# The product and recurrence stage of a hybrid encoder step on one core: two attention chunks in flight, fused level halves, two level banks, a table of steps

### Which function is being tuned?

```python
def hgrn_block(S, q, k, v, logf):                   # 4 heads, 128 x 128 state each
    b = jnp.cumsum(logf, axis=1)
    o_inter = jnp.einsum('blhk,bhkv->blhv', q * jnp.exp(b), S)
    decay = jnp.exp(jnp.where(causal, b[:, :, None] - b[:, None, :], -jnp.inf))
    A = jnp.einsum('btshk,bthk->btsh', decay * k[:, None], q)
    o_intra = jnp.einsum('btsh,bshv->bthv', A, v)
    b_last = b[:, -1]
    kd = k * jnp.exp(b_last[:, None] - b)
    S_new = jnp.exp(b_last)[..., None] * S + jnp.einsum('blhk,blhv->bhkv', kd, v)
    return S_new, o_inter + o_intra
...
o = rmsnorm(o, a_norm) * jax.nn.silu(g)
u, new_buf = causal_dwconv(cg * xv, conv_buf, conv_w)    # bg, cg, xv: 512 columns each of h @ w_in
y_b = (bg * u) @ w_pb
```

### What was edited?

- The loops over turns are written out, for all engines. The two halves of a level (decay_in and decay_out; q and k) lie side by side, so that one ScalarE exponential, one VectorE update and one VectorE multiply of 128x512 take the place of two of 128x256 each; q of a chunk is loaded into a buffer beside k by a fourth transfer. The exponentials, the decayed q and k, are fused likewise.
- The level products alternate between two PSUM banks (they shared one); the ring of the product tiles goes from four banks to three. The diagonal goes to the readout's bank.
- VectorE and ScalarE begin chunk c+1 before the last level, the state update and the norm of chunk c; TensorE has the mean of squares of chunk c-1 among the first levels of c.
- TensorE's steps are placed by a table RUNS, one row of 13 places for each chunk. 
- The high half of a weight tile is made on ScalarE (it was on GpSimd); the zeroing of decay_out goes from VectorE to GpSimd.

```diff
         rec = ExitStack()
         HW = H * P
-        R = sb(rec, "decay_in", [P, 2, HW])
-        Kc = sb(rec, "k_chunk", [P, 2, HW])
+        RL = sb(rec, "decays", [P, 2, 2, HW])
+        KQ = sb(rec, "k_q_chunk", [P, 2, 2, HW])
         Vc = sb(rec, "v_chunk", [P, 2, HW])
-        L = sb(rec, "decay_out", [P, HW])
-        Er = sb(rec, "exp_in", [P, 2, HW // 2])
-        El = sb(rec, "exp_out", [P, 2, HW // 2])
-        Ql = sb(rec, "q_level", [P, 2, HW // 2])
-        Kl = sb(rec, "k_level", [P, 2, HW])
-        Qb = sb(rec, "q_decayed", [P, HW])
-        Kd = sb(rec, "k_decayed", [P, HW])
+        E = sb(rec, "exp_decays", [P, 2, 2, HW // 2])
+        KQl = sb(rec, "k_q_level", [P, 2, 2, HW])
+        KQd = sb(rec, "k_q_decayed", [P, 2, HW])
+        R, L, Kc = RL[:, :, 0, :], RL[:, 0, 1, :], KQ[:, :, 0, :]
+        El, Er, Kl, Ql = E[:, :, 0, :], E[:, :, 1, :], KQl[:, :, 0, :], KQl[:, :, 1, 0:HW // 2]
+        Kd, Qb = KQd[:, 0, :], KQd[:, 1, :]
...
-            ring = pb(ctx, "p_ring", [P, 4, 512])
+            ring = pb(ctx, "p_ring", [P, NG, 512])
+            pl_odd = pb(ctx, "p_levels_odd", [P, 512])
+            p_level = (pl[:, 0, :], pl_odd[:, 0:HW // 2])
...
+            def decays_of(c, l):
+
+                hh, at = 1 << l, c % 2 * 2 * HW
+                n = HW >> (l + 1)
+                moved = pair_view(RL[:, :, :, :], at + HW, hh - HW, [[2 * hh, n], [1, hh]])
+                ends = pair_view(RL[:, :, :, :], at + 2 * hh - 1, -hh, [[2 * hh, n], [0, hh]])
+                return moved, ends
...
+                    def load_prompt_chunk(c):
+                        if c >= 2:
+                            hold(sp, "p_fin", c - 1)
+                            hold(sp, "p_state", H * (c - 1))
+                            hold(sp, "p_vT", c - 1)
+                        s, tok = c % 2, tokens(c)
+                        for dst, src in ((RL[:, s, 0, :], kfv_scratch[1, :, :, tok]), (KQ[:, s, 0, :], kfv_scratch[0, :, :, tok]),
+                                         (KQ[:, s, 1, :], Q[:, :, tok]), (Vc[:, s, :], kfv_scratch[2, :, :, tok])):
+                            sp.dma_start(heads(dst), src).then_inc(sem(f"p_in{s}"), 16)
...
-                    with pool.Fori(0, TURNS // 2, 1) as i:
-                        for q in range(2, 8):
-                            ws.split(pool, *slot(i, q), KD)
+                    def no_decay(c):
+                        if c >= 2:
+                            pool.wait_ge(sem("p_fin"), c - 1)
+                        pool.memset(RL[:, c % 2, 1, :], 0.0).then_inc(sem("p_L0"), 1)
+
+                    def low(q):
+                        ws.low(pool, *slot(q), width(q))
+
+                    no_decay(0)
+                    no_decay(1)
...
+                    def exponential(c, l):
+                        n = c * L7 + l
+                        if l == 0:
+                            loaded(act, c)
+                            act.wait_ge(sem("p_L0"), c + 1)
+                        else:
+                            act.wait_ge(sem("p_upd"), n)
+                        if n >= 2:
+                            act.wait_ge(sem("p_prod"), n - 1)
+                        act.activation(E[:, n % 2].rearrange("p a (n t) -> p a n t", t=1 << l), decays_of(c, l)[0], ACT.Exp) \
+                            .then_inc(sem("p_ex"), 1)
+
+                    def final_decays(c):
+                        act.wait_ge(sem("p_upd"), c * L7 + L7)
+                        act.activation(whole_decays(c), whole_decays(c), ACT.Exp).then_inc(sem("p_exf"), 1)
...
+                    exponential(0, 0)
+                    for c in range(CHUNKS):
+                        j, first = c // 2, c % 2 == 0
+                        if c:
+                            final_decays(c - 1)
+                        exponential(c, 1)
+                        if c:
+                            kd_out(c - 1)
+                        if first and c:
+                            high(3 * j + 1)
+                        exponential(c, 2)
+                        if c:
+                            squares(c - 1)
+                        v_out(c)
+                        if first:
+                            c_out(j, 0)
+                        exponential(c, 3)
+                        if c:
+                            rsqrt(c - 1)
+                        if first:
+                            c_out(j, 1)
+                        exponential(c, 4)
+                        if not first:
+                            high(3 * j + 3)
+                        exponential(c, 5)
+                        if first:
+                            c_out(j, 2)
+                        exponential(c, 6)
+                        if first:
+                            high(3 * j + 2)
+                        if c + 1 < CHUNKS:
+                            exponential(c + 1, 0)
+                    final_decays(CHUNKS - 1)
+                    kd_out(CHUNKS - 1)
+                    squares(CHUNKS - 1)
+                    rsqrt(CHUNKS - 1)
...
+                    def update(c, l):
+                        moved, ends = decays_of(c, l)
+                        dve.wait_ge(sem("p_ex"), c * L7 + l + 1)
+                        dve.tensor_tensor(moved, moved, ends, ALU.add).then_inc(sem("p_upd"), 1)
+
+                    def operands(c, l):
+                        n = c * L7 + l
+                        if n >= 2:
+                            dve.wait_ge(sem("p_lev"), n - 1)
+                        if l == 0:
+                            loaded(dve, c)
+                        dve.tensor_tensor(level_of(KQl[:, :, :, :], n % 2 * 2 * HW, l),
+                                          E[:, n % 2].rearrange("p a (n t) -> p a n t", t=1 << l),
+                                          level_of(KQ[:, :, :, :], c % 2 * 2 * HW, l), ALU.mult).then_inc(sem("p_prod"), 1)
...
+                    def take(c, l):
+                        n = c * L7 + l
+                        dve.wait_ge(sem("p_lev"), n + 1)
...
+                        dve.copy_predicated(out, mask, p_level[n % 2].rearrange("p (h n t) -> p h n t", h=H, t=hh)) \
+                            .then_inc(sem("p_taken"), 1)
+
+                    def decayed(c):
+                        dve.wait_ge(sem("p_exf"), c + 1)
+                        if c:
+                            dve.wait_ge(sem("p_on"), c)
+                            dve.wait_ge(sem("p_ms"), c)
+                        dve.tensor_tensor(KQd[:, :, :], whole_decays(c), KQ[:, c % 2], ALU.mult).then_inc(sem("p_fin"), 1)
...
+                    link(dve.memset(U[:, 0:2], 0.0))
+                    for c in range(CHUNKS):
+                        j, first, last = c // 2, c % 2 == 0, c == CHUNKS - 1
+                        update(c, 0)
+                        if c:
+                            take(c - 1, L7 - 1)
+                        operands(c, 0)
+                        update(c, 1)
+                        operands(c, 1)
+                        if first and c:
+                            b_out(j - 1, 1)
+                        update(c, 2)
+                        if c:
+                            state(c - 1)
+                        operands(c, 2)
+                        take(c, 0)
+                        if not first:
+                            history_in(j)
+                            conv_in(j, 0)
+                        update(c, 3)
+                        operands(c, 3)
+                        take(c, 1)
+                        if c:
+                            normed(c - 1)
+                        if first and c:
+                            b_out(j - 1, 2)
+                        elif not first and not last:
+                            conv_in(j, 1)
+                        update(c, 4)
+                        operands(c, 4)
+                        take(c, 2)
+                        if last:
+                            conv_in(j, 1)
+                        elif not first:
+                            conv_in(j, 2)
+                            conv[0]()
+                        update(c, 5)
+                        operands(c, 5)
+                        take(c, 3)
+                        if not first and not last:
+                            for n in (1, 3, 4):
+                                conv[n]()
+                        update(c, 6)
+                        operands(c, 6)
+                        take(c, 4)
+                        take_diagonal(c)
+                        if not first and not last:
+                            for n in (2, 5):
+                                conv[n]()
+                            histories(j)
+                            b_out(j, 0)
+                        take(c, 5)
+                        decayed(c)
...
+                    RUNS = ((5, 6, 6, 7, 7, 9, 10, 11, 12, 13, 14, 15, 15),
+                            (15, 15, 16, 17, 19, 20, 22, 23, 25, 26, 29, 30, 30),
```

(135 more changed lines are left out.)

201 lines of the change are left out of this document (101 added, 100 removed).

### What did one profiled run look like?

One profiled execution on the slowest core, in us unless ns is written; L12 is line 12 of the kernel. 1 busy time (PEld: TensorE's weight loads), 2 busy tenths in 40 slices (PEclk: granted clock), 3 DMA queues, 4 the chain that ended last, 5 costly groups with the idle time before them and its releaser, 6 DMA issues. The chain is left out here.

```text
span 1910.0 us, 25707 instructions
## 1 busy us (share of the span) xinstructions
PE 1785.5 (93%) x9865; PEld 1670.7 (87%) x9865; DVE 869.0 (45%) x1155; ACT 416.0 (22%) x648; POOL 551.5 (29%) x260
## 2 busy tenths in 40 slices
PE   4999898888888899999999999999999999999996
PEld 2898897887788899999878999999999999999994
DVE  5520244656566400222334565455455455454556
ACT  4342212222222311200144321120111111211203
POOL 1432411111011233243245142133132233231324
PEclk8899989999989999999999999999999999999998
DMA  9453323011210111211142320110110210201204
GB/s 363 147 210 133 132 71 89 28 40 33 63 39 6 39 33 49 77 49 34 37 135 88 100 67 23 55 55 14 63 44 22 66 44 22 66 12 55 88 22 159
DMA packets 141393, 137.05 MB, mean 72 GB/s; under 512 B 4515, under 2 KB 126610, under 8 KB 138258
## 3 DMA queue, kind: packets, MB, share of 16 engines
q1 hardware_dynamic: 138306, 124.40, 20.1%
q10 hardware_dynamic: 3024, 11.80, 1.6%
HBM read 116.99 MB, written 19.19 MB: 71 GB/s over the span
## 5 line engine op out<-in xcount | busy, mean ns | idle before, releaser
L184 PE MATMUL p_up<-h,wup_halves 128*128 128x384 f32 x3024 | 526.3, 334 | 0.7 <-POOL wup_halves L170 0.7
L184 PEld LDWEIGHTS p_up<-h,wup_halves 128*128 128x128 f32 x3024 | 524.7, 188 | 1.8 <-POOL wup_halves L170 1.0
L155 POOL TENSOR_TENSOR ws_halves<-ws_raw,ones 128x1024 fp32r<-128x1024 f32 (+1 forms) x60 | 101.5, 1692 | 664.2 <-PE p_ring L184 266.6
L1893 PE MATMUL p_down<-w_down_halves,mlp_hidden 128*128 128x512 f32 x1188 | 274.5, 391 | 6.4 <-DVE mlp_hidden L1763 3.4
L1893 PEld LDWEIGHTS p_down<-w_down_halves,mlp_hidden 128*128 128x128 f32 x1188 | 222.7, 189 | 55.6 <-DVE middle L1769 6.8
L170 POOL TENSOR_TENSOR wup_halves<-wup_raw,wup_halves 128x1024 fp32r<-128x1024 f32 x42 | 118.6, 2823 | 355.9 <-ACT wup_halves L165 355.9
L184 PE MATMUL p_mix<-h,ws_halves 128*128 128x384 f32 x1152 | 206.0, 338 | 10.4 <-SPq L123 6.6
L184 PEld LDWEIGHTS p_mix<-h,ws_halves 128*128 128x128 f32 x1152 | 203.5, 191 | 11.5 <-issue 11.5
L184 PE MATMUL p_ring<-h,ws_halves 128*128 128x384 f32 x864 | 190.0, 367 | 8.0 <-SPq L123 5.2
L1769 DVE TENSOR_TENSOR middle<-middle,p_down 128x512 f32<-128x512 f32 x180 | 123.1, 687 | 108.6 <-PE p_down L1893 105.8
L184 PEld LDWEIGHTS p_ring<-h,ws_halves 128*128 128x128 f32 x864 | 159.8, 203 | 12.0 <-issue 6.5
(11 more groups left out here) (230 smaller groups left out, 1754.0 us busy)
## 6 DMA issues: line engine op xcount, KB each, us to landing
wup_raw<-w_up SPq DMA_DIRECT2D x42, 512.0 KB, 3.8
w_ada_slice<-w_ada SPq DMA_DIRECT2D x16, 1024.0 KB, 7.5
ws_raw<-w_in SPq DMA_DIRECT2D x28, 512.0 KB, 5.5
w_down_raw<-w_down SPq DMA_DIRECT2D x11, 1024.0 KB, 5.9
w_ada_first<-w_ada SPq DMA_DIRECT2D x8, 1024.0 KB, 17.2
ws_raw<-w_bgate SPq DMA_DIRECT2D x16, 512.0 KB, 4.1
k_logf_v_scratch<-middle ACTq DMA_DIRECT2D x12, 576.0 KB, 2.9
x_after_mixer_scratch<-x_tile_mid SPq DMA_DIRECT2D x9, 512.0 KB, 2.6
```

The lines of the kernel that those rows point to most:

```text
L155: pool.tensor_tensor(hi, raw, ones[:, 0:1].unsqueeze(1).to_broadcast([P, k, P]), ALU.mult) \
L184: last = pe.matmul(out[:, 0:G], self.halves[:, s, a, kt * P:(kt + 1) * P], moving[:, b, kt, g * G:(g + 1) * G], start=(j == 0 and kt == 0) ...
L1893: last = pe.matmul(pdn[:, half, :], ff[:, a, f, t * P:(t + 1) * P], wd[:, b, f, half * HALF:(half + 1) * HALF], start=(j == 0 and f == 0), ...
```

### How fast was the old version?

| | |
|---|---|
| median of 3 runs | 1912.12 us |
| the profiled execution's own time | 1911.73 us |
| its span in the profile | 1910.0 us |
| busy PE (TensorE matmul) / PEld (weight load) | 1785.5 us (93%) / 1670.7 us (87%) |
| busy DVE / ACT / POOL | 869.0 us (45%) / 416.0 us (22%) / 551.5 us (29%) |
| stage of the change: first and last start of its product matmuls | 317.3 us / 632.0 us |
| granted TensorE clock: mean of the span | 0.971 |
| granted TensorE clock: each 80 us from 317 to 637 us | 0.94 |
| PE busy in the four stretches of 80 us from 317 to 637 us | 70.09, 66.15, 68.72, 65.16 us |
| DVE busy in the same four | 48.02, 49.94, 47.88, 49.96 us |

### What did the forecast say?

The prediction took TensorE to bound the stage, with only idle time and slow-clock stretches to gain: 34 us of idle and 8 us from fewer slow product runs, 1912 - 42 = 1870 us, range 1852 to 1890 us.

### Faster or slower?

The kernel now needs 3.7% less time.

The changed kernel takes 1840.84 us (median of 4 runs, 1839.17 to 1843.12) against 1912.56 us before, measured beside it (4 runs): 71.7 us less, ratio 0.9627, 95% interval [0.9611, 0.9644].

What follows compares the result with a forecast made beforehand.

Steps and rivals of the forecast that it cites:

- TensorE sets the end: In this stage TensorE is busy 270 of 320 us and all its work stays; only idle time and lower-clock stretches can go.
- Of 47.6 us idle, 34 go: TensorE's idle time before product runs, level products and readout: 34 us go; first load, last tail, a few misplaced steps stay.
- 8 us from fewer slow product runs: Product matmuls in the stage: 864 were busy 190.0 us, about 177 at 1.64 us a run; 8 us gain expected.
- The base of 1.64 us: Time of a run of 8 product matmuls later in a chunk, against 2.91 us after a wait of 3.92 us.
- Waits and clock were sized as two separate things: The sum for the stage took 34 us from TensorE's idle time and 8 us from fewer slow product runs.
- Fusing takes 20 us off VectorE: In each level two operations become one: some 20 of VectorE's 196 us go, plus 4 us zeroing, so it can stay ahead.
- ScalarE's high halves are added work off the path: The high halves added on ScalarE, like the fourth load, were taken to be off the path; no size given.
- A chunk's start is where the waits are: Waits for VectorE stand mostly at a chunk's start; running next first levels under the last tail should remove most.
- The strongest way to slower: In-order TensorE waits 0.7 us at each of the table's 104 places, 73 us instead of 47.6: about 1937 us; slower chance 0.04.

### Why was the prediction wrong?

The main cause of the 71.7 us is that TensorE, which does the same 1648 matmuls in the stage, no longer waits for VectorE in its own instruction order and so no longer loses its clock: its idle time in the stage fell from 52.5 to 6.4 us and its busy time from 270.1 to 245.5 us. The largest part, 41 us, needs the overlapped order of chunks and a table of places that fits it: with the chunks one after the other at the regular places of the kernel before, and all else of the change kept, the kernel took 1881.9 us. With the overlap and other regular places it took 1866.7 us, so 26 us are the uneven places under the overlap and 15 us what the overlap gives without them; uneven places in the serial order were not tried. The second level bank is a condition of it: with one bank under the overlap the kernel took 1888.9 us, because VectorE there copies a level out only after two further operations, while in the serial order one bank cost 3 us, which is within the scatter. The other 27 us come without overlap and second bank (1884.9 us): about 10 from the fused halves and 16 from what is left of the change when they are split again as well (1893.6 us), both known to several us only.

What is behind these 16 us can be read from the traces, though no run takes it apart. The kernel before has seven waits of TensorE of 3.5 to 4.1 us in mid-stage, 26 us in all, and behind each of them a stretch at half the clock, seven in all and none elsewhere from 337 to 637 us. Four of the waits, 3.51 us each, stand in the second chunk of a turn, where GpSimd makes the halves of a weight tile: beside it VectorE's two updates of the decays took 1.34 us and 2.44 us instead of 0.42 and 0.43, and the level product waited:

```profile
369.46 2.40 POOL L158 TENSOR_TENSOR ws_halves<-ws_raw,ws_halves 128x1024 fp32r<-128x1024 f32 x1
369.70 2.44 DVE L823 TENSOR_TENSOR decay_in<-decay_in 128x256 f32<-128x256 f32 x1
...
373.20 1.10 PE L891 MATMUL p_levels<-q_level,k_level 128*128 128x64 f32 x8 [3.51 <-DVE attention L809]
```

The change takes one of the two halves off GpSimd. The other three waits stand at the start of a turn. Ahead of one of them lies the end of a loop pass, which the written-out loops no longer have: TensorE stood 2.76 us and VectorE 3.97 us without a wait that the profile shows:

```profile
475.60 1.68 PE L184 MATMUL p_ring<-h,ws_halves 128*128 128x384 f32 x8 [2.76 <-issue]
...
481.22 0.48 DVE L790 MEMSET decay_out<- 128x512 f32 x1 [3.97 <-issue]
```

With the chunks in the old order, one bank and all operations split, the longest wait of TensorE between 337 and 609 us was 2.8 us, and one half-speed stretch was left there.

The prediction said 1870 us, 1852 to 1890; it was 1840.8. Point by point:

- *TensorE sets the end, its work stays, and only idle time and slow-clock stretches can be gained.* Right. Everything behind the stage took 1268.5 us against 1270.1.
- *Of 47.6 us idle, 34 go; some misplaced steps stay.* The direction was right, the size too small by 12 us. 46 us of the stage's 52.5 us went; no wait for VectorE was left, and what stayed is the barrier. The prediction's 47.6 us had 5.2 us from ahead of the stage in them, and left out 3.6 us of waits for the decayed k and for a transfer, and the barrier. The reserve of about a quarter for misplaced steps was a guess, from no row. A regular table did leave 18.6 us of waits for VectorE, so the guess described a table that is not fitted to VectorE's load; the one in the change is, with 10 to 12 product runs for an even chunk and 15 to 17 for the first three odd ones, which have VectorE's convolution beside them.
- *8 us from fewer slow product runs.* This is the term that failed most: busy time fell by 24.7 us. The sum looked at product matmuls alone, got 13 us from 190.0 less 177, and cut that to 8 for no stated reason. Two things were left out. The base of 1.64 us is a run standing by itself, while two runs with no step between them took 3.03 us; all 108 took 174.2 us. And the slow clock also slowed the attention's own steps: level products fell from 63.0 to 56.3 us. The trace of the stage before has 21.3 us of speed lost to the half clock (its mean clock, 0.93, says as much), 20.0 us of it in busy time, and the changed kernel still lost 2.8; the term should have been taken from there.
- *Waits and clock were sized as two separate things.* The second hangs on the first: with seven waits of 4.3 us put into the changed kernel it lost 49.2 us for 30.0 us of waiting, and the clock stood at half behind them; with seven of 1.4 us it lost 13.8 us for 9.6, and the clock stayed up. A removed wait of the long kind is worth about 1.6 times its length. This agrees with what the Trainium skill says in "TensorE: Matmul & The Clock Gate", Part 1, which has a full and a half rate of the array's clock and says that idleness takes it down to the half; the traces show 1.00 and 0.50, with 0.50 behind waits of 3.5 to 4.5 us.
- *Fusing takes 20 us off VectorE, zeroing 4 us more, so VectorE stays ahead.* The size was right (196.3 to 170.7 us busy, of which splitting the operations again gave back 19), the inference not needed: with all fused operations split again the changed kernel took 1842.5 us. VectorE has slack under the overlap either way.
- *ScalarE's high halves are added work off the path.* Off the path they are, but the other side of the move was missed: GpSimd had made them, and beside its work VectorE's update took 2.44 us instead of 0.43, four times with 3.51 us of waiting for TensorE.
- *A chunk's start is where the waits are, and the overlap takes them.* Of the 39.6 us of waits at levels and readout only 16.3 us, those for the first level's operands, stand at a chunk's start; 14.0 us are the four waits beside GpSimd, in the middle of a chunk. Nor did the start need the overlap: at a turn's start half of it was VectorE's own queue, three products with the conv output and the zeroing between the last q and the first level. With these out of the way, but no overlap, no fusing and one bank, the first level product came 3.3 us after q instead of 6.6, the half-speed stretch of this place was gone, and the kernel took 1893.6 us. Which of the removed pieces counts for how much wasn't tried.
- *The strongest way to slower: waits of 0.7 us at each of 104 places.* It did not come; the 0.7 us stood on no row, and regular places, with 18.6 us of waits at 104 places, would have been 26 us worse, still 46 us under the kernel before.

The second bank was not in the sum at all. The kernel before has the wait of level l for the copy of level l-1 in its code, and 18.2 us of waits of TensorE end with that copy. But the bank was not the cause of most of them: 14.0 us are the four waits beside GpSimd, where the level's own operands were ready only 0.3 us before the copy was done. The Trainium skill's page "PSUM — Partial Sum Buffer", section "PSUM bank collisions raise a hardware error", gives the reason for such a wait: two engines must not access one bank at the same time. No run here shows a collision; what one shows is the price of the wait, 48 us where the order has the copy late.

### What carries over to other kernels?

Where an in-order engine is the bottleneck and carries a dependent side job between its main work, ask of each step by how much its operands are early, and place the steps unevenly, as the helper's load is uneven: here regular places cost 26 us of a gain of 72. A change of order needs its buffers (the second bank cost 3 us to leave out in one order and 48 us in the other), so judge the two together. Price idle time of TensorE of about 4 us at more than its length, and take what the clock can give back from the stage's mean granted clock, not from one slow run. Where the bottleneck waits for a helper, look at what held the helper up: here it was four times the work of a third engine, and once the end of a loop pass.

### What did the runs show of the hardware?

- Waits of 1.2 to 1.5 us left the granted clock at 1.00; waits of 4.1 to 4.4 us put it to 0.50, in the kernel before for some 7 us (402 to 409 us). Waits of 3.51 us there were followed by 3.4 us at 0.50. Beyond their length seven long waits put into the changed kernel cost 2.7 us each, 2.4 of them in the stage.
- 25.5 us of waits in 14 pieces of up to 2.9 us, with one level bank under the overlap, cost 48 us; there too the clock fell, to 0.69 in the stretch from 397 to 417 us:

```profile
397.00:417.00 20.00, 15.93 (x66) 14.86 (x67) 7.47 (x13) 4.46 (x8) 0.00 (x0) 0.69 0.28 79
```

- In the serial order, 14.6 us of waits in eight pieces of up to 2.8 us left the clock at 1.00 in most stretches: of four waits of 2.76 us two were followed by 3.4 us at 0.50 and two were not. That a single wait's length does not tell it all is seen; what else does wasn't tried.
- Beside a GpSimd operation of 2.40 us on 128x1024 elements, a VectorE addition of 128x256 took 2.44 us instead of 0.43, four times out of four in the kernel before. The changed kernel has it too (an update of 128x512 took 2.39 us instead of 0.68 at 543 us), but no matmul waits for it there.
